# Four cores instead of eight: weight tiles held in TensorE as plain fp32, tokens moving

## What was changed

Only cores 0, 2, 4 and 6 work, each on 64 prompt tokens and 2 samples (66 columns); on the others every engine skips its program. The weight tile (128x128, fp32) is what TensorE holds, and the tokens move past it, also in fp32, so nothing is split, folded or turned, and the result lies in PSUM with its channels on partitions. There are 2944 such tiles; 64 of them (k and v) move 194 columns, since the 128 tokens of the window before a core's own go through the same products, and 256 of them move 68. The ring has 14 slots of 1 MB, the product goes through 4 banks of PSUM in turn, and the gate is applied tile by tile. Norms are applied to the operands before the product.

```diff
 
 CORES = 8
+WORKERS = 4
+STEP = CORES // WORKERS
...
+OWN = SEQ // WORKERS
+NS = CORES // WORKERS
 HALO = TAPS - 1
-T = HALO + OWN + 1
-W = OWN + 1
-ROWS = T + T % 2
...
-RAW = 11
-HI = 4
-ZS = 3
-MAIN = 3
...
+SLOT = KT * P
...
+WHOLE = B_DOWN
+CUTS = [0, KT, 2 * KT, FT]
+DOWN_PARTS = len(CUTS) - 1
+CHUNKS = WHOLE + MT * DOWN_PARTS
+LAST_CUTS = [2 * KT, 2 * KT + 8, FT]
+RING = 14
+ACC = 4
 V_PRE_MIX, V_POST_MIX, V_PRE_FFN, V_POST_FFN, V_CONV = 0, KT, 2 * KT, 3 * KT, 4 * KT
...
-        raw, _ = place("raw", [P, RAW, CHUNK], e)
-        w_lo, e = place("w_lo", [P, RAW, CHUNK], e, F32R)
-        w_hi, e = place("w_hi", [P, HI, CHUNK], e, F32R)
+        ring, e = place("ring", [P, RING, SLOT], e)
...
+        def working(engine):
+            return engine.If(engine.partition_id() % STEP == 0) if STEP > 1 else nullcontext()
...
+            with working(sp):
+                sp.dma_start(own_rows[:], x_own).then_inc(own_in, 16)
+                for c in range(CHUNKS):
+                    if c == 2:
+                        sp.dma_start(prev_rows[:], x_prev).then_inc(prev_in, 16)
+                    if c >= RING:
+                        sp.wait_ge(chunk_used, c - RING + 1)
+                    if c < WHOLE:
+                        sp.dma_start(ring[:, c % RING], weights[c]).then_inc(landed[c % RING], 16)
...
-            def high_part(c):
-                if c >= HI:
-                    act.wait_ge(chunk_used, c - HI + 1)
-                if c < WHOLE:
-                    act.wait_ge(raw_landed[c % RAW], 16 * (c // RAW + 1))
-                    nc.scalar.activation(w_hi[:, c % HI], raw[:, c % RAW], ACT.Copy).then_inc(hi_ready, 1)
-                else:
-                    for i, cols in pieces(c):
-                        act.wait_ge(piece_landed[i], 16)
-                        nc.scalar.activation(w_hi[:, c % HI, cols], raw[:, c % RAW, cols], ACT.Copy).then_inc(hi_ready, 1)
...
-            def product_out(b):
-                act.wait_ge(chunk_used, FIRST[b + 1])
-                if b >= ZS:
-                    act.wait_ge(fold_done, b - ZS + 1)
-                nc.scalar.activation(z[:, b % ZS], ps[:, b % MAIN, :], ACT.Copy).then_inc(z_ready, 1)
...
+            def bank_free(b):
+                before = b - ACC
+                if before < 0:
+                    pe.wait_ge(x_raw_out, b + 1)
+                elif before < B_KV:
+                    pe.wait_ge(q_out, before + 1)
+                elif before < B_CONV:
+                    pe.wait_ge(kv_out, before - B_KV + 1)
+                elif before < B_OUT:
+                    m, tap = divmod(before - B_CONV, TAPS)
+                    pe.wait_ge((c_out, u_ready, conv_done)[tap], m + 1)
+                elif before < B_FF:
+                    pe.wait_ge(sq_ready, before - B_OUT + 1)
+                    pe.wait_ge(gain_ready, before - B_OUT + 1)
+                elif before < B_DOWN:
+                    i, up = divmod(before - B_FF, 2)
+                    pe.wait_ge(h_ready if up else gated_ready, i + 1)
...
-                    out = ps[:, bank, at:at + cols.stop - cols.start]
-                    for i, weight in enumerate((w_hi[:, c % HI, cols], w_lo[:, c % RAW, cols])):
-                        mm = nc.tensor.matmul(out, op[:, QT * q + j, :], weight,
-                                              start=q == j == i == 0, stop=q == n - 1 and cols.stop == CHUNK and i == 1)
-                return mm
...
-            def fold(b, bank, matrix):
-                n = matrix.shape[1]
-                pe.wait_ge(z_ready, b + 1)
-                for m in range(MT):
-                    mm = nc.tensor.matmul(ps[:, bank, m * n:m * n + n], z[:, b % ZS, m * P:m * P + P], matrix,
-                                          start=True, stop=True)
-                mm.then_inc(fold_done, 1)
...
+            def multiply(b, k, last, weight, moving, n):
+                return nc.tensor.matmul(acc(b, n), weight, moving, start=k == 0, stop=k == last)
...
+            def operand_of(b, k):
+                if b < B_KV:
+                    return x_n[:, k, PREV:T], W
+                if b < B_CONV:
+                    return x_n[:, k, :], T
+                if b < B_OUT:
+                    return (x_n[:, k, PREV:T], W) if (b - B_CONV) % TAPS == 2 else (x_n[:, k, PREV - HALO:T], TC)
+                return (mix if b < B_FF else xf)[:, k, :], W
...
+                for b in range(B_DOWN):
+                    bank_free(b)
+                    pe.wait_ge(landed[b % RING], 16 * (b // RING + 1))
+                    if b == B_OUT:
+                        pe.wait_ge(pv_out, 2)
+                        pe.wait_ge(pvd_out, 1)
+                    for k in range(KT):
+                        if b == 0 and k % QUARTER == 0:
+                            pe.wait_ge(x_ready, k // QUARTER + 1)
+                        if b == B_KV and k % QUARTER == 0:
+                            pe.wait_ge(xp_ready, k // QUARTER + 1)
+                        if b == B_OUT and k >= AT:
+                            pe.wait_ge(conv_done, k - AT + 1)
+                        if b == B_FF and k % QUARTER == 0:
+                            pe.wait_ge(xf_ready, k // QUARTER + 1)
+                        moving, n = operand_of(b, k)
+                        mm = multiply(b, k, KT - 1, ring[:, b % RING, k * P:k * P + P], moving, n)
+                    mm.then_inc(chunk_used, 1)
...
+                for b in range(B_DOWN, BLOCKS):
+                    m = b - B_DOWN
+                    bank_free(b)
+                    for i in range(DOWN_PARTS):
+                        c = WHOLE + DOWN_PARTS * m + i
+                        if c < CHUNKS - 1:
+                            pe.wait_ge(landed[c % RING], 16 * (c // RING + 1))
+                        for k in range(CUTS[i], CUTS[i + 1]):
+                            if c == CHUNKS - 1 and k in LAST_CUTS:
+                                pe.wait_ge(piece_landed[LAST_CUTS.index(k)], 16)
+                            if m == 0 and i == DOWN_PARTS - 1:
+                                pe.wait_ge(h_ready, k + 1)
+                            elif m == 0 and k == CUTS[i]:
+                                pe.wait_ge(h_ready, CUTS[i + 1])
+                            at = (k - CUTS[i]) * P
+                            mm = multiply(b, k, FT - 1, ring[:, c % RING, at:at + P], h[:, k, :], W)
+                        mm.then_inc(chunk_used, 1)
...
-            def low_part(c):
-                if c < WHOLE:
-                    dve.wait_ge(hi_ready, c + 1)
-                    nc.vector.tensor_tensor(w_lo[:, c % RAW], raw[:, c % RAW], w_hi[:, c % HI].bitcast(F32),
-                                            ALU.subtract).then_inc(lo_ready, 1)
...
+                for i in range(FT):
+                    done(dve, B_FF + 2 * i)
+                    dve.wait_ge(sig_ready, i + 1)
+                    if i >= 2:
+                        dve.wait_ge(h_ready, i - 1)
+                    nc.vector.tensor_tensor(gated[:, i % 2], acc(B_FF + 2 * i, W), sig[:, i % 2], ALU.mult).then_inc(gated_ready, 1)
+                    done(dve, B_FF + 2 * i + 1)
+                    dve.wait_ge(gated_ready, i + 1)
+                    nc.vector.tensor_tensor(h[:, i], acc(B_FF + 2 * i + 1, W), gated[:, i % 2], ALU.mult).then_inc(h_ready, 1)
+                for m in range(MT):
+                    gained(B_DOWN + m, m, V_POST_FFN)
+                inverse(3)
...
+    cores = [shares[i // STEP] for i in range(CORES)]
```

More of the change, by code:

```diff
@@ L12 @@
-from contextlib import ExitStack
+from contextlib import ExitStack, nullcontext
 import concourse.bass as bass
@@ L37 @@
 FF = 5632
-IN = 4608
 EPS = 1e-6
 MASKED = -1e30
-OWN = SEQ // CORES
+OWN = SEQ // WORKERS
+NS = CORES // WORKERS
 HALO = TAPS - 1
-T = HALO + OWN + 1
-W = OWN + 1
-ROWS = T + T % 2
-LO = 64
+PREV = WINDOW
+W = OWN + NS
+T = PREV + W
+TC = HALO + W
 KEYS = WINDOW + OWN
 DKEYS = WINDOW + 1
+BIAS_N = KEYS + OWN
+HPT = P // OWN
+TPG = GROUP // HPT
+NT = KVH * TPG
 KT = D // P
@@ L53, with build_program @@
 CT = CONV // P
[L54 to L72, removed]
-RAW = 11
-HI = 4
-ZS = 3
-MAIN = 3
[L79 to L83, removed]
+AT = HEADS * HEAD // P
+KVT = KV // P
+MT = D // P
+SLOT = KT * P
+B_Q = 0
+B_KV = B_Q + AT
+B_CONV = B_KV + 2 * KVT
+B_OUT = B_CONV + TAPS * CT
+B_FF = B_OUT + MT
+B_DOWN = B_FF + 2 * FT
+BLOCKS = B_DOWN + MT
+WHOLE = B_DOWN
[5 more added lines that the diff above has]
+ACC = 4
 V_PRE_MIX, V_POST_MIX, V_PRE_FFN, V_POST_FFN, V_CONV = 0, KT, 2 * KT, 3 * KT, 4 * KT
 NVEC = V_CONV + TAPS * CT
-K_IDENT, K_FLIP, K_FOLD, K_FOLDQ = 0, P, 2 * P, 2 * P + T
-K_VEC = K_FOLDQ + W
+K_IDENT, K_FLIP, K_VEC = 0, P, 2 * P
 NCONST = K_VEC + NVEC
[L91 to L100, removed]
+UW = HALO + OWN + TAPS * NS
+UN = UW - HALO
+QUARTER = KT // 4
+def build_program(nc, x_own, x_prev, weights, w_down, cache_k, cache_v, state, rel_bias, sinks, sinks_dec,
+                  key_mask, constants, onehot, y_t, kv_t, u_rows, k_cache, v_cache, bias_rows):
```

(215 more changed lines are left out.)

1095 lines of the change are left out of this document (427 added, 668 removed).

## What the kernel has to compute

```python
D_MODEL = 2048; IN_DIM = 4608; D_FF = 5632
x = rms_norm(h, norm_pre_mix)
q, k, v, gb, gc, hc = split_proj(x @ w_in)        # 2048 x 4608
a = window_attention(q, k, v, sinks, bias)        # 16 heads, 4 kv heads, window 128
c = gb * causal_conv(gc * hc, conv_w)             # width 3
h = h + rms_norm(concat(a, c) @ w_out, norm_post_mix)          # 2048 x 2048
x = rms_norm(h, norm_pre_ffn)
y = (silu(x @ w_gate) * (x @ w_up)) @ w_down      # 2048 x 5632 twice, 5632 x 2048
h = h + rms_norm(y, norm_post_ffn)
```

## The kernel as it stood

| | |
|---|---|
| time, median of 3 runs | 609.55 us |
| span of the profiled execution, slowest core | 599.5 us (cores: 594.0 to 599.5) |
| busy PE / PEld / DVE / ACT / POOL | 472.1 / 354.1 / 453.5 / 397.4 / 71.3 us |
| mean granted TensorE clock of the cores | 0.949 to 0.966 |
| DMA of the core | 196.11 MB, mean 327 GB/s; the weight queue's packets take 96.2% of the 16 engines' span |
| `w_lo` on VectorE (L847), `w_hi` on ScalarE (L437), 177 whole chunks each | 403.8 us, 335.6 us busy |
| weight chunk, from issue to landing | 27.2 us (median) |
| chain that ended last | DMA 47%, PE 24%, DVE 15%, ACT 7% |

### One profiled run, no edit

The page is one execution under the profiler, slowest core; times in us unless marked ns, Lnnn a source line. Parts: engine busy times, 40 slices in busy tenths (PEclk is TensorE's granted clock), DMA queues, the critical chain, the costliest instruction groups (busy, mean ns, idle before and its releaser), DMA issues.

```text
span 599.5 us, 5492 instructions; the slowest of 8 cores (594.0 to 599.5 us)
## 1 busy us (share of the span) xinstructions
PE 472.1 (79%) x2084; PEld 354.1 (59%) x2084; DVE 453.5 (76%) x322; ACT 397.4 (66%) x328; POOL 71.3 (12%) x69
## 2 busy tenths in 40 slices
PE   1599999799699799977777776777787767777795
PEld 1367767687568687655555554555565545554573
DVE  2488687868697879977777777777677777777794
ACT  4486667656685689766666666676666676666774
POOL 4015120732500000001010010100101100000000
PEclk9899997889999779999999999999899999999997
DMA  8999999999999999999999999999999999999991
GB/s 244 339 334 337 330 320 341 323 345 342 340 336 341 341 333 338 341 345 343 342 337 343 338 343 340 344 339 341 323 350 339 345 342 335 335 344 340 328 283 42
DMA packets 31034, 196.11 MB, mean 327 GB/s; under 512 B 3787, under 2 KB 4539, under 8 KB 8188
## 3 DMA queue, kind: packets, MB, share of 16 engines
q1 hardware_dynamic: 30144, 194.57, 96.2%
q0 software_dynamic: 720, 0.99, 0.8%
q10 hardware_dynamic: 144, 0.21, 0.1%
HBM read 195.38 MB, written 0.63 MB: 327 GB/s over the span
## 4 chain that ended last, share of the span: by engine, by line
DMA 47%; PE 24%; DVE 15%; ACT 7%; issue 2%; SPq 2%; POOL 1%; DVEq 0%; ACTq 0%; POOLq 0%
DMA raw<-in_weights 47%; PE ps L595 16%; DVE w_lo L847 13%; ACT w_hi L437 6%; PE ps L607 2%; PE ps L616 2%; PE ps L623 2%; SPq L312 2%; POOL conv_tap L402 0%; POOL conv_acc L403 0%; DVE prev_gain L897 0%; POOL conv_acc L400 0%; PE ps L716 0%; PE ps L718 0%; PE ps L760 0%
## 5 line engine op out<-in xcount | busy, mean ns | idle before, releaser
L847 DVE TENSOR_TENSOR w_lo<-raw,w_hi 128x2048 fp32r<-128x2048 f32 x177 | 403.8, 2294 | 110.2 <-ACT w_hi L437 109.7
L437 ACT ACTIVATE w_hi<-raw 128x2048 fp32r<-128x2048 f32 x177 | 335.6, 1910 | 132.5 <-DMA raw<-in_weights 120.3
L595 PE MATMUL ps<-w_hi,ffn_op 128*128 128x512 f32 x352 | 150.1, 426 | 56.6 <-DVE w_lo L847 52.3
L595 PE MATMUL ps<-w_lo,ffn_op 128*128 128x512 f32 x352 | 141.8, 403 | 0.0
L595 PEld LDWEIGHTS ps<-w_hi,ffn_op 128*128 128x128 f32 x352 | 68.1, 194 | 93.9 <-DVE w_lo L847 52.0
L595 PE MATMUL ps<-w_hi,h_op 128*128 128x512 f32 x177 | 75.2, 425 | 32.3 <-DVE w_lo L847 30.2
L595 PE MATMUL ps<-w_hi,x_op 128*128 128x512 f32 x144 | 63.1, 438 | 20.8 <-DVE w_lo L847 20.8
L595 PEld LDWEIGHTS ps<-w_lo,ffn_op 128*128 128x128 f32 x352 | 68.4, 194 | 12.9
L595 PE MATMUL ps<-w_lo,h_op 128*128 128x512 f32 x177 | 70.5, 399 | 0.0
L595 PEld LDWEIGHTS ps<-w_hi,h_op 128*128 128x128 f32 x177 | 33.7, 191 | 55.2 <-DVE w_lo L847 37.9
L595 PE MATMUL ps<-w_lo,x_op 128*128 128x512 f32 x144 | 60.7, 421 | 0.0
(11 more groups left out here) (187 smaller groups left out, 290.6 us busy)
## 6 DMA issues: line engine op xcount, KB each, us to landing
raw<-in_weights SPq DMA_DIRECT2D x177, 1024.0 KB, 27.2
raw<-in_weights SPq DMA_DIRECT2D x27, 256.0 KB, 11.9
prev_rows<-in_x_prev SPq DMA_DIRECT2D x1, 1024.0 KB, 17.0
bias<-bias_rows POOLq DMA_DIRECT2D x4, 80.0 KB, 8.5
own_rows<-in_x_own SPq DMA_DIRECT2D x1, 288.0 KB
out_y_t<-y_out SPq DMA_DIRECT2D x2, 132.0 KB, 1.8
raw<-in_weights SPq DMA_DIRECT2D x2, 128.0 KB, 11.0
const<-in_constants ACTq DMA_DIRECT2D x1, 206.0 KB, 4.9
```

Source lines behind the costliest of these rows:

```text
L437: nc.scalar.activation(w_hi[:, c % HI], raw[:, c % RAW], ACT.Copy).then_inc(hi_ready, 1)
L595: mm = nc.tensor.matmul(out, op[:, QT * q + j, :], weight, start=q == j == i == 0, stop=q == n - 1 and cols.stop == CHUNK and i == 1)
L847: nc.vector.tensor_tensor(w_lo[:, c % RAW], raw[:, c % RAW], w_hi[:, c % HI].bitcast(F32), ALU.subtract).then_inc(lo_ready, 1)
```

## Expected

The prediction took the weight stream to bound the kernel before, and TensorE (385 us) and the stream to compete after. It summed 470 us of stream + 3 + 7 + 10 us of ends to 490 us, range 468 to 530.

## On the chip

New time over old: 2.069, so slower.

The change makes the kernel slower: 1262.41 us (median of 4 runs, 1261.86 to 1263.15) against 609.64 us, a ratio of 2.069, 95% interval 2.064 to 2.074. All four working cores take the same time (1255.2 to 1261.0 us in the profiled execution); the other four end after 7 us.

What follows compares the result with a forecast made beforehand.

Steps and rivals of the forecast that it cites:

- The bound before: Kernel before the change: bound by its weight stream, about 340 GB/s for 196 MB, with the high/low split working behind it.
- A tile's time on TensorE: Weight products: 115 to 121 ns for each of 2880 tiles, 331 to 348 us; 385 us for TensorE with everything.
- the sum: TensorE's weight tiles: 2880 at 331 to 348 us, plus 21 us for the 64 of 194 columns.
- the price of a moved column: Plain fp32 products: 4 cycles a column at 2.4 GHz, so 66 columns need 110 ns, less than the weights' 115.
- the term for the 64 tiles of 194 columns: Weight tiles that move 194 columns: they add 21 us to TensorE's time.
- The sign: Whole kernel: faster with chance 0.93, no change 0.02, slower 0.05.
- the way to the other side: TensorE: weights and columns don't overlap, 225 ns a tile, 662 us for 2944, kernel about 710 us; slower has 0.05.
- The stream: Weight stream of a working core: between 385 and 577 us, taken as 470 us at 417 GB/s.
- The ends and the rest: 3 us before the stream, 7 to 8 after it, 10 between span and time; attention, norms and transposes about 25.

## Review

### Why the prediction was wrong

**Main cause.** The kernel took 1262.4 us instead of 490 because TensorE sets its pace, not the stream of weights. Each of the 2944 products with an fp32 weight tile of 128x128 is two records with a weight load each, and the load sets the time of a record: 213 ns at the slow clock whether 33 or 66 columns move past (and at the full clock, in the kernel before, 60 ns with 64 weight columns where 128 take 115). These 5888 records take 1190 us of the span of 1261. Two parts of it were measured separately. The clock: with the columns of all but the 64 tiles of k and v moved twice, and nothing else changed, the granted clock went from 0.55 to 0.99 and the time from 1262.4 to 742.6 us, so the slow clock costs 520 us. The fp32 weights: with only the upper 16 bits of each value (bf16, one record for a product) the kernel took 550.2 us with those columns moved four times, near the full clock, and 561.4 us with columns moved once, at the slow one, and its stream was the limit in both.

**The bound before: right.** The stream bounded the kernel before, and the split on ScalarE and VectorE ran behind it. VectorE lost 379 us of work and ScalarE 353, and nothing of that reached the end.

**A tile's time on TensorE, put at 115 ns (385 us for all of TensorE's work): the step that failed.** Two readings of the trace before the change went wrong. First, "eight products within 0.92 us", 128x128 fp32 weights with 33 columns, near the end. The row has eight records, but the loop in the kernel multiplies two tiles twice: four fp32 products, two records each, 230 ns for a product. The page before had the proof in its counts. Here are a group of fp32r products and one of plain fp32, of the same 22 blocks:

```profile
L595 PE MATMUL ps<-w_hi,ffn_op 128*128 128x512 f32 x352 | 150.1, 426 | 56.6 <-DVE w_lo L847 52.3
L616 PE MATMUL ps<-fold_ffn,z 128*128 128x33 f32 x176 | 21.4, 266 | 0.0
```

22 blocks have 4 chunks of 4 products, 352, as the fp32r line shows, and 4 folds, 88, where the fp32 line has 176. So 2944 tiles are 5888 records, and even at 112 to 114 ns for a record TensorE needs 660 to 670 us for them and not the 352 to 369 of the sum.

Second, the price of a moved column: the prediction had read that a product of 128 columns takes 214 ns, 4 cycles a column at 2.4 GHz, between 114.8 and 116.3 us. The clock there was half; this window of the kernel before says so in its third column from the end:

```profile
114.50:117.00 2.50, 2.50 (x12) 2.14 (x11) 2.19 (x1) 0.23 (x1) 2.50 (x1) 0.50 0.99 331
```

The duration of a weight load tells the clock too: 332 ns in those records, 333 ns in the feed-forward and down products of the kernel after, 190 ns in them with the columns doubled. It is the surer sign at the start. This piece of the chain of the kernel after has 213 ns a record and weight loads of 333 ns, while the clock column says 1.00:

```profile
15.11 13.66 PE ps L446 x64
```

The two mistakes hid each other: at half the clock one record of 2 cycles a column looks like a whole product of 4 at the full clock. So the term for the 64 tiles of 194 columns, 21 us, was right by luck: with all the other columns doubled, and the clock at 1.0, their 128 records took 21.07 us, 165 ns each.

**The clock was not a term at all.** The prediction took 2.4 GHz for the whole kernel, since before the change it was granted 0.95 on average, with 512 columns a product. After it the clock of the slowest core is at 0.5 from about 42 to 68 us and again from about 162 us to the end, although TensorE is busy for 98% of the span. It was neither the number of working cores (with all eight working, 1260.9 us at the same mean clock) nor the weight loads as such, since these are as many with the columns doubled. What the engine did differently there is move columns. That this brings the clock back is shown; what exactly lowers it is not. The same records of 66 and 68 columns ran at 1.0 from 136 to 150 us in the kernel after, and with all eight cores working two cores had 1.0 from 40 to 60 us where the other six had 0.5 on the same program. The Trainium skill, "TensorE: Matmul & The Clock Gate", section "Part 1: The HAM clock gate", has the two levels of 1.2 and 2.4 GHz. The trace agrees: a record takes 213 ns where the column is at 0.50 and 112 where it is at 1.00, but for the start.

**The sign: wrong, and the way to the other side named for another reason.** The prediction had the kernel faster with a chance of 0.93. For slower it named 710 us, if weights and columns don't overlap, with a chance of 0.05. Without the clock's part the kernel takes 742.6 us, near that, but by coincidence: loads and columns do overlap, a record takes 213 ns with 33 and with 66 columns at the slow clock, and at the full one 112 ns with 68 and 113.6 with 132. The price came out near because twice the records cost about what a missing overlap would.

**The stream, put at 470 us (417 GB/s): right for one core, never reached here, and too short for the slowest core.** The slowest working core read 408 to 421 GB/s between 10 and 40 us, against 340 before the change. The prediction left open whether a core or a shared limit holds; with all eight cores working the changed kernel read 323 to 348 GB/s a core in the same 30 us, so the silent cores make the difference. With one bf16 record for a product and four times the columns, one of the four cores held 420 GB/s from 100 to 450 us and ended at 499.6 us. The other three ended at 528.7 to 546.9 us, so even with TensorE out of the way the kernel takes 550 us, above the forecast range, and the cause of that is open. The Trainium skill, "HBM Reference", section "Specifications (TRN2)", gives about 425 GB/s for a core that streams alone; the 420 GB/s of that core agree within 1 to 2%. In the changed kernel such a stream only fills the ring of 14 slots and then waits for TensorE: the mean over the span is 157 GB/s.

**The ends and the rest: the first too large, the second too small.** 10 us were added for the difference between span and time. In one and the same execution they differ by 2 us (span 1261.0, time 1262.8); the 10 us lay between two executions. The rest of the span, attention, norms, start and end, was put at 35 us and is 70 with the columns doubled (span 739.3 us less 5888 x 113.6 ns), of which 6.5 us belong to the tiles of 194 columns.

### What to carry to other kernels

Before a duration becomes a price, count its records against the loops of the kernel: here an fp32 product is two records with a weight load each, and a tile of 128x128 costs about 225 ns at 2.4 GHz and 427 at 1.2, with 33 or 66 tokens alike at the slow clock. Read the granted clock in the very window that a row comes from, hold it against the duration of a weight load there, and ask what the change does to the clock, not only to the work: holding the weights and moving few columns can leave TensorE fully busy at half its clock. When a change takes work off engines that wait anyway and gives it to a third, compare the third, chunk for chunk, with the time in which a chunk arrives (6.8 us against 2.5 here) before looking at what is saved.

### What the runs showed of the hardware that was not expected

- More work made the kernel faster: with 132 columns moved for every 66, TensorE did the same records in 113.6 instead of 213.4 ns, and 1262.4 us became 742.6.
- A record of 128 fp32 weight columns takes 213 ns at 1.2 GHz with 33 and with 66 columns moved, and at 2.4 GHz 112 ns with 68 and 113.6 with 132; with 64 weight columns and 33 moved it takes 60 ns at 2.4 GHz. A bf16 product of 66 columns takes under 65 ns at 1.2 GHz, one record with a shorter load. No run changes only one of the two; an estimate from these prices is that at 1.2 GHz half of the records alone would leave 2944 x 213 ns = 628 us of TensorE, still more than the stream needs, and at 2.4 GHz 330 us, less than it needs. The Trainium skill, "TensorE: Matmul & The Clock Gate", section "Weight-path perf modes", states that the fast weight load is on for 128 weights unless they are FP32. The bf16 record, shorter at the same clock than the fp32 one, agrees with it.
- With half of the cores silent, the others read about 420 GB/s each instead of 340; with all eight working, the same kernel read 323 to 348. In the two bf16 runs that used this rate to the end, one core of four held it from 100 us to its last weights (spans 499.6 and 499.3 us) and the others fell in some windows of 50 us to between 292 and 393 GB/s. It was core 2 once and core 0 once, and the cause is open.
- The profile's clock column says 1.00 at the start of the changed kernel, where fp32 weight loads take 333 ns and records 213, as at 1.2 GHz later on.
